# Every fourth group of expert slots is summed on VectorE instead of by TensorE's diagonal matmul

### What does this kernel compute?

```python
def block(args):
    xb, eb, gb = args                          # 128 tokens
    down = jnp.take(expert_down, eb, axis=0)   # [128, 8, 16, 1024]
    up = jnp.take(expert_up, eb, axis=0)
    act = jax.nn.gelu(jnp.einsum("phkd,pd->phk", down, xb), approximate=False)
    return jnp.einsum("phk,phkd->pd", gb * act, up)
...
y = peer(x, w_peer_query[l], peer_sub_keys[l], peer_down[l], peer_up[l])
x = layer_norm(DEEPNORM_ALPHA * x + y, ln_ffn_gain[l], ln_ffn_bias[l])
```

### What was edited?

Every fourth group (g % 4 == 1) is no longer given a diagonal and matmuls. VectorE takes its two up rows, multiplies each by its weight per token and adds it to a running total in SBUF, two groups after that group's dots; the total starts as ALPHA times the stream, and the final sum adds the total and the PSUM accumulator. Buffers of those groups come free with VectorE's addition. Counts of semaphores follow, and two weight pairs instead of three are kept resident, which makes room for the total.

```diff
@@ -40,13 +40,17 @@
 GROUPS = TILES * SLOTS // PAIR
 TGROUPS = SLOTS // PAIR
 DEPTH = 4
+TOTAL_STEPS = 1 + PAIR * (TGROUPS // 4)


 _ROUNDS = -(-GROUPS // (RING // PAIR))
 _SHORT = _ROUNDS * (RING // PAIR) - GROUPS
 PLACE = [j for r in range(_ROUNDS) for j in range(RING // PAIR - ((r + 1) * _SHORT // _ROUNDS > r * _SHORT // _ROUNDS))]
+ON_VECTOR = [g for g in range(GROUPS) if g % 4 == 1]
+ON_TENSOR = [g for g in range(GROUPS) if g % 4 != 1]
+VECTOR_LAG = 2
 WRING = 2
-KEPT = 3
+KEPT = 2
 BANKS = 4


@@ -194,6 +198,7 @@
         expert = sb("expert", [P, TILES, SLOTS], U32)
         gate = sb("gate", [P, TILES, SLOTS])
         x1 = sb("x1", [P, TILES, D])
+        total = sb("total", [P, TILES, D])
         hdot = sb("hdot", [P, DEPTH, PAIR])
         hact = sb("hact", [P, DEPTH, PAIR])
         diag = sb("diag", [P, 2, PAIR, P])
@@ -219,6 +224,7 @@
         gathered = [sem(f"gathered{b}") for b in range(RING)]
         dots_done, gelu_done, gated, diag_ready = sem("dots_done"), sem("gelu_done"), sem("gated"), sem("diag_ready")
         up_done, acc_read = sem("up_done"), sem("acc_read")
+        total_step = [sem(f"total_step{t}") for t in range(TILES)]
         out_ready, stored = sem("out_ready"), sem("stored")
         passed = [sem("vector_passed"), sem("pool_passed")]
         pool_engine = nc.gpsimd
@@ -259,12 +265,23 @@

             return at(b, 16 * PLACE.count(PLACE[g]), 16 * PLACE[:g + 1].count(PLACE[g]))

+        def on_tensor(b, g):
+
+            return at(b, len(ON_TENSOR), sum(n <= g for n in ON_TENSOR))
+
+        def on_vector(b, g):
+
+            t = g // TGROUPS
+            return at(b, TOTAL_STEPS, 1 + PAIR * sum(n // TGROUPS == t and n <= g for n in ON_VECTOR))
+
         def used_before(b, g):

             n = max([m for m in range(g) if PLACE[m] == PLACE[g]], default=None)
             if n is None:
-                return at(b, GROUPS, max(m for m in range(GROUPS) if PLACE[m] == PLACE[g]) + 1 - GROUPS) if started(b) else None
-            return at(b, GROUPS, n + 1)
+                if not started(b):
+                    return None
+                b, n = b - 1, max(m for m in range(GROUPS) if PLACE[m] == PLACE[g])
+            return (total_step[n // TGROUPS], on_vector(b, n)) if n in ON_VECTOR else (up_done, on_tensor(b, n))

         def settle(eng):

@@ -325,7 +342,8 @@
                     if g % TGROUPS == 0:
                         pool.wait_ge(experts_published, at(b, TILES, t + 1))
                     if used_before(b, g) is not None:
-                        pool.wait_ge(up_done, used_before(b, g))
+                        let_go, value = used_before(b, g)
+                        pool.wait_ge(let_go, value)
                         settle(pool)
                     for i in range(PAIR):
                         buf = buffer(g, i)
@@ -426,17 +444,24 @@

                 t, s0 = g // TGROUPS, (g % TGROUPS) * PAIR
                 act.wait_ge(dots_done, at(b, GROUPS, g + 1))
+                if g - DEPTH in ON_VECTOR:
+                    act.wait_ge(total_step[(g - DEPTH) // TGROUPS], on_vector(b, g - DEPTH))
+                elif g - DEPTH + GROUPS in ON_VECTOR and started(b):
+                    act.wait_ge(total_step[TILES - 1], on_vector(b - 1, g - DEPTH + GROUPS))
                 act.activation(hact[:, g % DEPTH, :], hdot[:, g % DEPTH, :], ACT.Gelu).then_inc(gelu_done, 1)
                 act.wait_ge(gelu_done, at(b, GROUPS, g + 1))
                 for i in range(PAIR):
                     ins = act.activation(hact[:, g % DEPTH, i:i + 1], hact[:, g % DEPTH, i:i + 1], ACT.Copy,
                                          scale=gate[:, t, s0 + i:s0 + i + 1])
                 ins.then_inc(gated, 1)
+                if g in ON_VECTOR:
+                    return
+                n = ON_TENSOR.index(g)
                 act.wait_ge(gated, at(b, GROUPS, g + 1))
-                if g > 1 or started(b):
-                    act.wait_ge(up_done, at(b, GROUPS, g - 1))
+                if n > 1 or started(b):
+                    act.wait_ge(up_done, at(b, len(ON_TENSOR), n - 1))
                 for i in range(PAIR):
-                    ins = act.activation(diag[:, g % 2, i, :], ident, ACT.Copy, scale=hact[:, g % DEPTH, i:i + 1])
+                    ins = act.activation(diag[:, n % 2, i, :], ident, ACT.Copy, scale=hact[:, g % DEPTH, i:i + 1])
                 ins.then_inc(diag_ready, 1)

             def head(b):
@@ -646,14 +671,16 @@

             def up(b, g):

+                if g in ON_VECTOR:
+                    return
                 t, s0 = g // TGROUPS, (g % TGROUPS) * PAIR
                 if g % TGROUPS == 0 and started(b):
                     pe.wait_ge(acc_read, at(b, TILES, t - 1))
-                pe.wait_ge(diag_ready, at(b, GROUPS, g + 1))
+                pe.wait_ge(diag_ready, on_tensor(b, g))
                 for i in range(PAIR):
                     buf = buffer(g, i)
                     for n in range(2):
-                        last = pe.matmul(acc[:, t, n * 512:n * 512 + 512], diag[:, g % 2, i, :],
+                        last = pe.matmul(acc[:, t, n * 512:n * 512 + 512], diag[:, ON_TENSOR.index(g) % 2, i, :],
                                          rows[:, buf, 1, n * 512:n * 512 + 512],
                                          start=s0 + i == 0, stop=s0 + i == SLOTS - 1, skip_group_check=True)
                 last.then_inc(up_done, 1)
@@ -935,7 +962,7 @@
                         dve.wait_ge(mix_step, count())
                         if started(b):

-                            dve.wait_ge(diag_ready, at(b - 1, GROUPS, TGROUPS * (t + 1)))
+                            dve.wait_ge(gated, at(b - 1, GROUPS, TGROUPS * (t + 1)))
                         dve.tensor_tensor(gate[:, t, :].rearrange("p (h k) -> p h k", h=PH), topv[:, :, :],
                                                gsum[:, 1, :].unsqueeze(2).to_broadcast([P, PH, TOPK]), ALU.mult).then_inc(mix_step, 1)
                         dve.wait_ge(mix_step, count())
@@ -967,6 +994,7 @@

                     dve.wait_ge(stored, at(b - 1, 16 * TILES, 16 * (t + 1)))
                 dve.tensor_copy(x1[:, t, :], x1n[:, t, :]).then_inc(published, 1)
+                dve.tensor_scalar(total[:, t, :], x1n[:, t, :], ALPHA, None, ALU.mult).then_inc(total_step[t], 1)

             def finish(b, t):

@@ -978,9 +1006,9 @@
                     n += 1
                     return at(b, FIN_STEPS * TILES, FIN_STEPS * t + n)

-                dve.wait_ge(up_done, at(b, GROUPS, TGROUPS * (t + 1)))
-                dve.scalar_tensor_tensor(out=out, in0=out, scalar=ALPHA, in1=acc[:, t, :],
-                                         op0=ALU.mult, op1=ALU.add).then_inc(acc_read, 1)
+                dve.wait_ge(up_done, on_tensor(b, TGROUPS * (t + 1) - 1))
+                dve.wait_ge(total_step[t], on_vector(b, TGROUPS * (t + 1) - 1))
+                dve.tensor_tensor(out, total[:, t, :], acc[:, t, :], ALU.add).then_inc(acc_read, 1)
                 yield
                 dve.wait_ge(acc_read, at(b, TILES, t + 1))
                 for i in range(2):
@@ -1017,11 +1045,25 @@
                                                    ALU.mult, ALU.add, hdot[:, g % DEPTH, i:i + 1])
                 ins.then_inc(dots_done, 1)

+            def add(b, g):
+
+                if g not in ON_VECTOR:
+                    return
+                t, first = g // TGROUPS, on_vector(b, g) - PAIR
+                dve.wait_ge(gated, at(b, GROUPS, g + 1))
+                for i in range(PAIR):
+                    dve.wait_ge(total_step[t], first + i)
+                    dve.scalar_tensor_tensor(out=total[:, t, :], in0=rows[:, buffer(g, i), 1, :],
+                                             scalar=hact[:, g % DEPTH, i:i + 1], in1=total[:, t, :],
+                                             op0=ALU.mult, op1=ALU.add).then_inc(total_step[t], 1)
+
             def head(b):

                 output = finish(b - 1, 1) if started(b) else None
                 for g in range(HEAD):
                     dots(b, g)
+                    if g >= VECTOR_LAG:
+                        add(b, g - VECTOR_LAG)
                     if output and 2 <= g <= 4:
                         next(output)

```

### What did one profiled run look like?

How to read it: one execution, slowest core, us unless ns; L and a number is a source line. 1 busy time by engine, 2 the same in 40 slices (tenths; PEclk the granted TensorE clock), 3 DMA queues, 4 the chain that set the end, 5 groups by cost and what they waited for, 6 DMA issues and landing times.

```text
span 3459.1 us, 36088 instructions
## 1 busy us (share of the span) xinstructions
PE 3023.4 (87%) x10624; PEld 1799.6 (52%) x10624; DVE 2045.5 (59%) x4817; ACT 882.6 (26%) x2952; POOL 1110.7 (32%) x1028
## 2 busy tenths in 40 slices
PE   8987689999999678999999868999999977877776
PEld 7875245666755234666665424566665523322222
DVE  2227785454377686645457778546546878655454
ACT  2001224322122222522222222432212222322222
POOL 0000433333233343323223433333233334434432
PEclk9999899999999889999999989999999988999999
DMA  4333999999989998989999998999999999999997
GB/s 160 133 122 111 416 355 389 357 355 406 374 348 372 405 359 342 397 337 392 401 351 381 396 368 350 402 355 362 405 368 363 368 386 381 408 427 427 427 427 329
DMA packets 169265, 1229.42 MB, mean 355 GB/s; under 512 B 18784, under 2 KB 18912, under 8 KB 20064
## 3 DMA queue, kind: packets, MB, share of 16 engines
q0 software_dynamic: 147456, 1073.81, 77.5%
q1 hardware_dynamic: 20448, 148.99, 10.8%
q10 hardware_dynamic: 1152, 4.19, 0.3%
HBM read 1222.72 MB, written 4.19 MB: 355 GB/s over the span
## 4 chain that ended last, share of the span: by engine, by line
PE 58%; DVE 19%; DMA 13%; issue 8%; ACT 2%; DVEq 1%; POOL 0%; POOLq 0%; SPq 0%; ACTq 0%
PE ps L656 28%; PE ps L515 16%; DMA rows<-rows_dram,expert 13%; DVE rows L1016 6%; PE ps L510 4%; PE ps L620 3%; PE ps L607 3%; DVE vr L700 1%; DVE pick8k L907 1%; DVE pick8k L912 1%; DVE ret L914 1%; PE ps L528 1%; PE ps L549 1%; DVE maskedT L703 1%; PE ps L641 1%
## 5 line engine op out<-in xcount | busy, mean ns | idle before, releaser
L656 PE MATMUL ps<-rows,diag 128*128 128x512 f32 x4096 | 1908.5, 617 | 355.2 <-ACT diag L439 355.0
L332 POOL DMA_INDIRECT rows<-rows_dram,expert x1024 | 1110.5, 1084 | 2315.0 <-PE ps L656 1769.0
L1016 DVE CUSTOM_DVE_ANT_0 rows<-rows,x 128x1024 f32<-128x1024 f32 x1024 | 1226.0, 1224 | 764.7 <-DMA rows<-rows_dram,expert 727.4
L656 PEld LDWEIGHTS ps<-rows,diag 128*128 128x128 f32 x4096 | 785.7, 197 | 1375.1 <-issue 873.5
L515 PE MATMUL ps<-xT,weights 128*128 128x256 f32 x2560 | 569.8, 381 | 4.5 <-DVE ret L819 3.6
L515 PEld LDWEIGHTS ps<-xT,weights 128*128 128x128 f32 x2560 | 488.2, 191 | 98.6 <-issue 35.1
L439 ACT ACTIVATE diag<-const,hact 128x128 f32<-128x128 f32 x1024 | 355.2, 394 | 643.9 <-PE ps L656 633.1
L429 ACT ACTIVATE hact<-hdot 128x2 f32<-128x2 f32 x512 | 102.5, 200 | 1200.9 <-DVE hdot L1016 1200.2
L432 ACT ACTIVATE hact<-hact,gate 128x1 f32<-128x1 f32 x1024 | 245.6, 286 | 16.7
L620 PEld LDWEIGHTS ps<-weights,merged 128*128 128x128 f32 x1024 | 116.3, 192 | 7.6 <-issue 7.6
L510 PEld LDWEIGHTS ps<-weights,xT 128*128 128x128 f32 x1024 | 116.5, 192 | 6.6 <-issue 6.6
(11 more groups left out here) (135 smaller groups left out, 1448.3 us busy)
## 6 DMA issues: line engine op xcount, KB each, us to landing
weights<-weights_dram SPq DMA_DIRECT2D x128, 1024.0 KB, 7.9
rows<-rows_dram,expert POOLq DMA_INDIRECT x1024, 10.2
xT<-xT_dram SPq DMA_DIRECT2D x4, 1024.0 KB, 4.8
x1n<-xn_dram SPq DMA_DIRECT2D x4, 1024.0 KB, 13.4
out_dram<-x ACTq DMA_DIRECT2D x8, 512.0 KB, 8.9
kept_weights<-weights_dram SPq DMA_DIRECT2D x3, 1024.0 KB, 10.2
par<-par_dram SPq DMA_DIRECT2D x1, 2308.0 KB, 20.9
const<-const_dram SPq DMA_DIRECT2D x1, 714.0 KB, 8.2
```

The lines of the kernel that those rows point to most:

```text
L332: pool.indirect_dma_start(out=rows[:, buf].rearrange("p a d -> p (a d)"), out_offset=None, in_=rows_d, in_offset=bass.IndirectOffsetOnAxis ...
L656: last = pe.matmul(acc[:, t, n * 512:n * 512 + 512], diag[:, g % 2, i, :], rows[:, buf, 1, n * 512:n * 512 + 512], start=s0 + i == 0, stop ...
L1016: ins = dve.tensor_tensor_reduce(rows[:, buf, 0, :], rows[:, buf, 0, :], x1[:, t, :], 1.0, 0.0, ALU.mult, ALU.add, hdot[:, g % DEPTH, i:i ...
```

### What were the times without the change?

| | before |
|---|---|
| time, median of 3 runs | 3460.09 us (3458.14 to 3460.24) |
| span of the profiled execution | 3459.1 us |
| TensorE matmul busy | 3023.4 us (87%) |
| VectorE busy | 2045.5 us (59%) |
| ScalarE busy | 882.6 us (26%) |
| GpSimd busy | 1110.7 us (32%) |
| DMA moved | 1229.42 MB, mean 355 GB/s |
| gather queue's share of the 16 DMA engines | 77.5% |

### Did it help?

The kernel now needs 0.75% less time.

The changed kernel takes 3433.36 us (median of 4 runs, 3431.55 to 3438.8) against 3459.4 us for the kernel before beside it: ratio 0.9925, 95% interval 0.9905 to 0.9946. It is faster by 26 us, under a fifth of the 145 us that were forecast, and outside the range.

The account below looks back on a forecast made before the run. It took TensorE to bound the mixed stretches, VectorE's selection chain the selection stretches and DMA the last block. Sum: 3460 - 150 + 15 = about 3325 us, lowered to 3315 for faster DMA; range 3235 to 3400 us.

Parts of the forecast that it names:

- the sum had 15: Whole kernel: the amount added back to the time after the saving, 3460 - 150 + 15 = about 3325 us.
- the sum had 150: Three blocks with mixer work: a saving of about 50 us per block, 150 us over three.
- 10 that were taken off the sum at the end: Whole kernel: about 3325 us lowered to 3315 us, since the DMA may come nearer to 427 GB/s.
- TensorE bounds the mixed stretches and has 1.86 us of diagonal matmul per slot to give: Mixed stretch, 1320 to 1880 us: TensorE busy 546 of 560 us; a quarter fewer slots takes 79 us off.
- The DMA takes over before all of the relief is cashed: Same stretch: about 208 MB need 487 us at 427 GB/s or 519 at about 400; expected 500 to 510 us.
- The saving is about 50 us per block: Stretch of 560 us in each of three mixed blocks: falls to 500 to 510 us, saving about 50 us each.
- Most of the additions in the selection stretch fit into VectorE's waits, perhaps 5 us per block do not: Selection stretch, 1080 to 1320 us: 27 us of additions on 185 busy of 240 us; perhaps 5 us do not fit.
- In the last block the DMA is the limit and TensorE's relief buys nothing: Last block, without mixer work: DMA at 427 GB/s, share 1.01, is the limit; relief of TensorE saves nothing.
- 1.3 us per addition: VectorE: 256 multiply-adds over 128x1024 at about 1.3 us each, 330 us in all.
- One more streamed weight pair costs about 8 us: Weight loads: one more streamed pair per block, 3 MB in all, costs about 8 us of DMA.
- The strongest rival, VectorE stalling on ScalarE's gate, with buffers returned later and 3490 us: Additions wait for ScalarE's gate, stalling VectorE 25 us or more per block; buffers return later; about 3490 us; slower 0.09.

### Why was the prediction wrong?

The forecast was 3315 us, range 3235 to 3400, and 3433.36 us were measured; the direction was right. **The main cause of the small gain is that VectorE's additions fall in part into the stretches in which VectorE itself sets the pace, its selection of experts.** A block has 128 groups of two slots. Its groups 0 to 31 run beside the selection for the second tile; in the three mixed blocks, groups 32 to 95 run beside the mixer of the next block, and 96 to 127 beside its queries and the first tile's selection. With the additions cut to 64 of 1024 columns, and everything else of the change in place, the kernel takes 3345.2 us, 88 us less; of the 84 us between the two profiled executions, 54 lie in groups 0 to 31. With the additions alone put on top of the kernel before, it takes 3550.7 us, 90 us more. With every fourth group moved to VectorE in groups 32 to 95 only, the kernel takes 3393.2 us; with every fourth group moved in the other groups only, 3516.7 us. So the forecast missed by 118 us: about 73 because the additions cost 88 us where the sum had 15, about 35 because the saving without them is 115 us where the sum had 150, and 10 that were taken off the sum at the end for a DMA nearer to 427 GB/s.

- *TensorE bounds the mixed stretches and has 1.86 us of diagonal matmul per slot to give.* Right. In groups 32 to 95 of a mixed block TensorE was busy 417 of 420 us, and the change took 30 to 33 us per block off these groups. (The gathers begin at 343.6 us and not at about 390, on which nothing rests.)
- *The DMA takes over before all of the relief is cashed.* Right. The changed kernel moves 408 GB/s there at DMA share 0.99; halving most of the remaining diagonal matmuls, with the additions already nearly free, took 58 us off TensorE's busy time and 7 us off the stretch. The Trainium skill (DMA: Bandwidth & Descriptors, Where 436 GB/s comes from) puts the ceiling of the 16 ports into SBUF at 435.2 GB/s. The trace agrees with that: the steadiest slices show 427 GB/s, just below it.
- *The saving is about 50 us per block.* This term was too large: 31 us per block were measured in groups 32 to 95, 93 us in three blocks against 150. The stretch that was summed, 560 us long, reached into groups 96 to 127, which alternate between queries on TensorE and selections on VectorE. A busy TensorE there does not mean that relief pays: with the change made at both ends of a block only, these groups took 4.7 us less in three blocks together, and with the whole change but nearly free additions 8.7 us less. Even with the additions nearly free, groups 32 to 95 would have saved only 36 us per block (about 385 against 420 us).
- *Most of the additions in the selection stretch fit into VectorE's waits, perhaps 5 us per block do not.* This is the step that failed most, although the forecast itself called this stretch ruled by VectorE. 16 additions of 1.28 us make 20.5 us per 32 groups; 9.6, 11.9 and 13.1 us of them landed on groups 0 to 31 of the mixed blocks. The room for them was read from a busy sum of 185 of 240 us. Of the 55 us not busy there, 20 were waits for gathered rows, 8 were two pauses for which the profile shows no wait, 7 were waits for ScalarE, and the rest was in short pieces, such as gaps of tenths of a microsecond between operations that need each other's results. That the rows come late because VectorE's own chain delays the return of buffers is likely, but not shown. In the last block's selection VectorE was not busy for 29.0 of 171.4 us before, and for 29.7 of 190.4 after, so in sum none of its idle time was used.
- *In the last block the DMA is the limit and TensorE's relief buys nothing.* True of its groups 32 to 95, at 427 GB/s, but the price on VectorE was put at nothing without a reason. Its groups 0 to 31, with a selection beside them, went from 171.4 to 190.4 us, and the block as a whole lost 26.6 us. The additions alone, on top of the kernel before, cost this block 17.9 us; with the whole change but nearly free additions it lost 6.3 us.
- *1.3 us per addition.* Right, 1282 ns. The Trainium skill (VectorE: DVE Perf Modes, the section on the TRN2 errata) gives (N + 151)/0.96 ns for a float32 tensor_tensor, which makes an estimate of 1224 ns for 1024 columns. By that, the trace agrees for the dots, 1224 ns; the addition with its scalar per partition measured 58 ns more.
- *One more streamed weight pair costs about 8 us.* Not seen: two resident pairs in the kernel before gave a ratio of 1.0001 (0.9986 to 1.0017), so at most 6 us. The forecast's sum has 15 us in all, which three times 5 us of additions already fill; the 8 us were hardly in it.
- *The strongest rival, VectorE stalling on ScalarE's gate, with buffers returned later and 3490 us.* The stall did not occur: VectorE was idle for 4.6 us in all before 256 additions. Its other half, buffers that return too late, is at most a smaller part of the loss. In the last block's selection, which lost 19.0 us, 3.4 us were lost with VectorE still letting the buffers go two groups late but with short additions, and 12.5 us with full additions that hold no buffer. The first leaves up to 3.4 us and the second 6.5 us for late buffers and TensorE's lower clock together.

What stays open is the 7.6 us that groups 32 to 127 of the last block lost. In groups 64 to 95 of that block, without selection or mixer, the kernels can be compared. The rows are, in this order, the kernel before, full additions on top of it that hold no buffer, the change, the change in groups 32 to 95 only, and the change with short additions:

```profile
core 0: us, PE busy (x) PEld busy (x) DVE busy (x) ACT busy (x) POOL busy (x), PEclk, DMA share, GB/s
3116.60:3270.50 153.90, 115.78 (x248) 45.28 (x248) 83.79 (x143) 42.68 (x157) 67.85 (x64) 0.99 1.01 427
3205.70:3359.90 154.20, 116.11 (x248) 45.23 (x248) 102.96 (x159) 42.69 (x157) 63.11 (x65) 0.99 1.01 427
3082.70:3244.00 161.30, 102.75 (x189) 41.66 (x190) 104.35 (x162) 37.82 (x141) 66.15 (x65) 0.82 0.99 413
3049.80:3212.50 162.70, 101.00 (x189) 40.63 (x190) 104.17 (x162) 37.81 (x141) 68.44 (x65) 0.82 0.99 412
3000.10:3157.70 157.60, 101.72 (x186) 41.23 (x187) 89.00 (x160) 37.80 (x141) 70.26 (x64) 0.82 1.00 420
```

The additions by themselves cost nothing here: 154.2 us against 153.9, at the same 427 GB/s. The change took 161.3 us, which is 7.4 us more, at 413 GB/s. This loss comes only where VectorE also lets buffers go and TensorE does less, and the longest wait of GpSimd for a buffer grew from 7.6 to 11.0 us. So the late release of buffers is the likely cause, but TensorE's clock fell in the same kernels, and no run changes the moment of the release alone.

### What carries over to other kernels?

Before work is moved to an engine with 40% idle time, cut the span by the phases of its schedule and price the move in each phase. It costs where the receiving engine's chain sets the pace. It brings something only where the giving engine sets the pace, and only up to the next limit. Here the same kind of move was worth 67 us in one half of the groups and cost 56 us in the other half. An idle share that is made of short gaps and of waits for late rows is little room for more work.

### What did the runs show of the hardware that was not expected?

- TensorE's granted clock fell where it was relieved. In the last block's selection it was 0.88 before, with TensorE busy 126 of 171 us, and 0.79 after, with 111 of 190 us (a mean over its two levels, 1.2 and 2.4 GHz); over the whole span the mean of a diagonal matmul rose from 617 to 662 ns. It set little of the time there: with short additions the clock was about as low, 0.81, and the stretch was within 3.4 us of before. In the mixed stretches it took back a part of the relief: in groups 32 to 95 of block 1, 32 slots of 1.86 us, 60 us, left TensorE, but at a clock of 0.97 instead of 1.00 its busy time fell by only 46 us.
- With the stream of weights beside the gathers the DMA reached 419 GB/s when TensorE and VectorE were both relieved, near the 427 GB/s of gathers alone. The share of 0.94 at 371 to 380 GB/s in the kernel before was not a DMA near its limit, as one might read it, but left about a tenth of the rate unused.
